# Sample attention and setup of a decoder step: eight key buffers, values issued by GpSimd, turns of x moved forward

## The chip, the core and the metric

The kernel runs on one core of a Trainium2 chip. The core has five engines, each with its own instruction queue: TensorE (PE) multiplies and transposes, VectorE (DVE), ScalarE (ACT) and GpSimd (POOL) work elementwise, SyncE (SP) issues transfers. Sixteen DMA engines move the bytes; they are fed from SP's and ACT's hardware queues and from GpSimd's software queue. Engines wait for one another by semaphores, which here are all written by hand. The metric is the device time of one execution, in microseconds.

## The reference

One inference step of a hybrid decoder layer, for a prompt of 256 tokens and for 8 samples of 8 new tokens, each with a past of 1024 tokens that lies in a paged cache (8 pages of 128 tokens per sample, page numbers in `page_table`). Cut to what matters here:

```
mod = silu(c) @ w_ada + b_ada                 # 6 x 2048 modulation values, 9 rows of c
h   = x * (1 + sc1) + sh1
q, k, v, u, ga, gb = split(h @ w_in)
past_k = cache_k[page_table];  past_v = cache_v[page_table]     # samples only
att = stick_breaking(q, [past_k, k], [past_v, v])   # 8 heads of 128:
      z = q.k * scale + bias;  w = exp(log_sigmoid(z) + sum of later log_sigmoid(-z));  out = w @ v
y_s = glu(gelu(S5(u)));  merged = sigmoid(ga)*(att @ w_att) + sigmoid(gb)*(y_s @ w_ssm)
x   = LN(alpha*x + (1+g1)*(merged @ w_out));  then a convolutional FFN and a second LN
```

Outputs are y, the new k and v rows, and the final states. The large products are done as three products of split operands each.

## The kernel before, in words

*Setup.* All activations stand transposed, 128 channels on the partitions and 320 tokens along them. `w_ada` comes in units of 1 MB through a ring of four slots (`ring`). Four units make a block of 512 modulation values; PE reads a unit (line 888) and adds 1 to `unit_done`, on which SP waits before it reloads the slot (line 339 sends, line 441 issues). After four units ACT copies the block to rows, and PE turns them (line 897); DVE adds the bias (line 1510). Blocks 0 to 7 are done ahead of the projections; 24 blocks are done in all. Between the blocks PE turns other inputs (line 862) into four PSUM banks, from which DVE copies them (line 1481): parameters (`setup[1:4]`), the S5 matrices b and c (`setup[4:12]`), and x (`setup[12:28]`, three matmuls each). DVE meanwhile does a chain of small steps for the S5 coefficients; a table `pieces` says after how many of them it turns to the next block, and `tiles(q)` modulates four tiles of x (h = x * scale + shift, lines 1516 to 1520), which need that quarter's blocks and x.

*Attention.* A pass of the loop `attend(i)` works on two samples: it flips the keys of sample i (eight pages, each eight transposes, line 977; ACT and DVE copy the halves to `kTp`, two buffers) and scores them (line 992, one score per two pages), and it finishes sample j = i - 1. To this end it turns j's scores (line 1002), computes the scores of a prompt head and of the new keys (`head_scores`, lines 1011 to 1015), then DVE and ACT do softplus, PE sums (lines 1022 to 1028, the last with GpSimd's running sums `sR`, line 742), DVE and ACT make the weights, and PE multiplies them with the values (`outputs`, lines 1033 to 1045; its last matmul signals `pv_rows`). PE's order in a pass: flip 0, score of j, flip 1, turn and head scores, flip 2, score, flips 3 and 4, score, sums, flips 5 and 6, score, outputs, flip 7, turn of the outputs.

*Who issues.* SP issues both keys and values (lines 500, 503, 506). For each page it reads the page number from SBUF into a register (line 488). Key pages have three slots (`KSLOTS`); page p waits until the page that was in its slot has been flipped. Values have eight buffers and are loaded for sample j during pass j + 1, after `pv_rows` of the sample before. GpSimd stages a head's keys, its values and the sample's new keys (`kh`, `vh`, `k_new`, lines 729 to 732) for `head_scores`, then `q_cols` (line 735), then `sR`. Its stores of u, v and k rows ahead of the loop (lines 713 and 714) signal `u_stored`, `v_stored`, `k_stored`; `vnew`, the sample's new value rows, is read back from the stored rows.

## Time and profile before

| | |
|---|---|
| three runs | 2502.19, 2503.74 (median), 2507.70 us |
| the profiled execution | 2507.43 us, span 2505.8 us, mean granted clock 0.927 |
| busy | PE 88%, DVE 48%, ACT 30%, GpSimd 12% of the span |
| chain that ended last | PE 74%, DMA 9%, DVE 8%, SP's queue 3% |
| data moved | 462 MB, mean 184 GB/s |
| waits of PE for w_ada units (line 888) | 51.1 us |
| waits of PE for key pages (line 977) | 47.2 us |

The span is the time from the first to the last instruction on the core. A wait is the idle time of an engine ahead of an instruction, with what ended it. "PEq", "SPq", "POOLq" are the sequencers of the engines, which handle registers and issue transfers; their work is not counted as busy. Times of one execution are used for durations, and the runs' median for the kernel.

### The profile page before, as it was taken

What the parts mean: (1) busy time and instruction counts of PE and PEld (TensorE: products, weight loads), DVE (VectorE), ACT (ScalarE), POOL (GpSimd) and SP (SyncE); (2) the same over time, 40 slices, a digit from 0 to 9 for tenths busy, and PEclk for the clock granted to TensorE, in tenths of its full rate; (3) what the DMA queues carried; (4) which work ended last, traced back from release to release, by engine and by line L of the source; (5) the groups of instructions that cost most, each with busy time, mean ns of one, the idle gap of its engine ahead of it and who ended that gap; (6) DMA issues with size and microseconds to landing.
All of it is one profiled execution on the core that took longest, in us unless ns stands there. A gap on an engine that the chain in (4) does not pass through costs nothing.

```text
span 2505.8 us, 42632 instructions
## 1 busy us (share of the span) xinstructions
PE 2208.5 (88%) x15405; PEld 1993.2 (80%) x15405; DVE 1201.1 (48%) x1794; ACT 741.8 (30%) x945; POOL 305.9 (12%) x588
## 2 busy tenths in 40 slices
PE   3779999999987777815899969999999999999996
PEld 1358888888875554614799959999999999999995
DVE  1843333222234444270665466664566456546665
ACT  0022232223214433002323235432333233333323
POOL 0025455000011111102000020000011001001102
PEclk9679999999988888657899988999999999999999
DMA  9778888878757666304567623545554455365441
GB/s 280 284 254 262 273 274 264 273 244 250 249 196 285 255 254 232 112 20 144 160 195 211 159 76 101 151 126 154 158 150 130 139 168 151 112 174 151 126 126 55
DMA packets 585906, 462.08 MB, mean 184 GB/s; under 512 B 16978, under 2 KB 511538, under 8 KB 585506
## 3 DMA queue, kind: packets, MB, share of 16 engines
q1 hardware_dynamic: 574539, 436.68, 57.2%
q0 software_dynamic: 4672, 15.44, 1.8%
q10 hardware_dynamic: 6624, 9.02, 1.1%
q8 instruction: 43, 0.70, 0.1%
q14 instruction: 28, 0.23, 0.0%
HBM read 437.51 MB, written 23.58 MB: 184 GB/s over the span
## 4 chain that ended last, share of the span: by engine, by line
PE 74%; DMA 9%; DVE 8%; SPq 3%; issue 3%; ACT 2%; POOL 1%; DVEq 0%; ACTq 0%; POOLq 0%
PE bank L936 20%; PE bank L938 20%; PE bank L937 20%; DMA ring<-in_w_ada 6%; PE bank L888 3%; DMA kpage<-in_cache_k 2%; DVE wL L1504 2%; PE bank L1042 1%; PE bank L1113 1%; PE bank L977 1%; SPq L488 1%; PE bank L992 1%; PE bank L862 1%; PE bank L1173 1%; PE bank L1169 1%
## 5 line engine op out<-in xcount | busy, mean ns | idle before, releaser
L936 PE MATMUL bank<-hH,wH 128*128 128x320 f32 x2432 | 764.5, 314 | 25.9 <-DVE hL L1961 17.3
L938 PE MATMUL bank<-hH,wL 128*128 128x320 f32 x2432 | 755.0, 310 | 0.0
L937 PE MATMUL bank<-hL,wH 128*128 128x320 f32 x2432 | 755.0, 310 | 0.0
L936 PEld LDWEIGHTS bank<-hH,wH 128*128 128x128 f32 x2432 | 459.2, 189 | 86.8 <-issue 76.1
L1499 DVE TENSOR_TENSOR wL<-ring,wH 128x2048 fp32r<-128x2048 f32 (+3 forms) x208 | 391.5, 1882 | 266.3 <-ACT wH L1222 266.2
L937 PEld LDWEIGHTS bank<-hL,wH 128*128 128x128 f32 x2432 | 460.0, 189 | 0.0
L938 PEld LDWEIGHTS bank<-hH,wL 128*128 128x128 f32 x2432 | 459.8, 189 | 0.0
L1222 ACT ACTIVATE wH<-ring 128x2048 fp32r<-128x2048 f32 (+3 forms) x208 | 330.0, 1587 | 384.0 <-PE bank L938 379.1
L1504 DVE TENSOR_TENSOR wL<-pring,wH 128x2048 fp32r<-128x2048 f32 x64 | 173.2, 2708 | 383.9 <-ACT wH L1227 383.9
L936 PE MATMUL bank<-fH,wH 128*128 128x320 f32 x704 | 220.1, 313 | 11.3 <-DVE fL L1994 11.3
L937 PE MATMUL bank<-fL,wH 128*128 128x320 f32 x704 | 219.5, 312 | 0.0
L938 PE MATMUL bank<-fH,wL 128*128 128x320 f32 x704 | 219.3, 312 | 0.0
L888 PE MATMUL bank<-ring,c_cols 128*32 128x512 f32 x768 | 118.6, 705 | 51.1 <-DMA ring<-in_w_ada 51.1
L936 PEld LDWEIGHTS bank<-fH,wH 128*128 128x128 f32 x704 | 133.8, 190 | 12.4 <-DVE fL L1994 12.4
L937 PEld LDWEIGHTS bank<-fL,wH 128*128 128x128 f32 x704 | 134.0, 190 | 0.0
L938 PEld LDWEIGHTS bank<-fH,wL 128*128 128x128 f32 x704 | 133.9, 190 | 0.0
L977 PE MATMUL bank<-ident,kpage 128*128 128x128 f32 x512 | 79.1, 307 | 53.8 <-DMA kpage<-in_cache_k 47.2
L977 PEld LDWEIGHTS bank<-ident,kpage 128*128 128x128 f32 x512 | 65.7, 159 | 72.1 <-DMA kpage<-in_cache_k 27.6
L1227 ACT ACTIVATE wH<-pring 128x2048 fp32r<-128x2048 f32 x64 | 121.8, 1904 | 0.0
L830 POOL COPY rows_out<-ext 128x2 f32 x88 | 17.0, 193 | 783.7 <-ACT ext L1443 783.7
L1443 ACT ACTIVATE ext<-bank 128x256 f32<-128x256 f32 x88 | 34.0, 386 | 224.6 <-PE bank L938 221.6
L1701 DVE COPY kTp<-bank 128x512 f32<-128x512 f32 x64 | 44.2, 690 | 114.7 <-PE bank L992 68.9
(384 smaller groups left out, 2756.0 us busy)
## 6 DMA issues: line engine op xcount, KB each, us to landing
ring<-in_w_ada SPq DMA_DIRECT2D x96, 1024.0 KB, 9.8
ring<-in_w_up SPq DMA_DIRECT2D x88, 1024.0 KB, 5.7
pring<-in_w_in SPq DMA_DIRECT2D x64, 1024.0 KB, 7.6
kpage<-in_cache_k SPq DMA_DIRECT2D x64, 512.0 KB, 5.5
vpage<-in_cache_v SPq DMA_DIRECT2D x64, 512.0 KB, 5.7
ring<-in_w_down SPq DMA_DIRECT2D x32, 768.0 KB, 4.7
ring<-in_w_down SPq DMA_DIRECT2D x32, 640.0 KB, 4.4
ring<-in_w_out SPq DMA_DIRECT2D x16, 1024.0 KB, 5.8
```

Of the source, the lines that this page charges most:

```text
L488: return ds(sp.value_load(pages[0:1, ds(i * PAGES + p, 1)], min_val=0, max_val=n_phys - 1), 1)
L888: last = t.matmul(bank[2][k * QUAD:(k + 1) * QUAD, :], c_cols[:, unit * UNITS + k, :], wide(ring[s])[:, k, :], start=(unit == 0), stop=(un ...
L936: t.matmul(acc, a[:, k, :], high[:, k, :], start=(k == 0), stop=False)
L937: t.matmul(acc, a[:, k, :], low[:, k, :], start=False, stop=False)
L938: last = t.matmul(acc, b[:, k, :], high[:, k, :], start=False, stop=(k == K - 1))
L977: last = t.transpose(bank[flip_banks[p % 2][h // 4]][:, (h % 4) * P:(h % 4 + 1) * P], kpage[p % KSLOTS][:, h * HD:(h + 1) * HD], ident[:])
L1222: a.activation(wH[cc % 2][:, 0:K, :], ring[cc][:, 0:K, :], ACT.Copy).then_inc(S["hi_done"], 1)
L1227: a.activation(wH[e][:], pring[e][:], ACT.Copy).then_inc(S["hi_done"], 1)
L1443: a.activation(ext[cc][:, 2:2 + NP], b[:, 0:NP], ACT.Copy).then_inc(S["conv_ev"], 1)
L1499: v.tensor_tensor(wL[cc % 2][:, 0:K, :], ring[cc][:, 0:K, :], wH[cc % 2][:, 0:K, :].bitcast(F32), SUB)\
L1504: v.tensor_tensor(wL[e][:], pring[e][:], wH[e][:].bitcast(F32), SUB).then_inc(S["split_done"], 1)
L1701: v.tensor_copy(kTp[p % 2][:, 0:4, :].rearrange("p h k -> p (h k)"), bank[2 * (p % 2)][:]).then_inc(S["kt_dve"], 1)
```

## The change: more key buffers, another issuer, another order of the setup

It does four things. (1) `KSLOTS` becomes 8: each key page of a sample has its own buffer, five of them where the projections' operand `h` stood. Page p of sample i waits only until page p of sample i - 1 has been flipped; the page in the last buffer, which lies over the token-major values, waits in addition for `v_stored`. (2) SP issues keys alone. The values and `vnew` are issued by GpSimd, at the end of its part of a pass, for sample i, after `pv_rows` of sample i - 1 (for the first sample after the stores of v and k). GpSimd reads the page numbers itself. (3) In the setup the parameters' turns stand ahead of block 0, all sixteen turns of x behind block 0, and those of b and c behind block 2 rather than 3; the table of DVE's pieces and the places of `tiles` follow. (4) The ring's `unit_landed` semaphores are merged with `ring_landed`; the later rounds count from 24 instead of 0.

The core of the diff:

```diff
-KSLOTS = 3
+KSLOTS = PAGES
@@ buffers
-    kpage = [at(f"kpage{i}", [P, AW], o) for i, o in enumerate((r_split, r_split + 4096, r_vtok + 2 * AW * 4))]
+    kpage = [at(f"kpage{i}", [P, AW], o) for i, o in enumerate((*range(r_h, r_h + 5 * AW * 4, AW * 4), r_split, r_split + 4096, r_vtok + 2 * AW * 4))]
@@ ring
-        return (n - GLU) // RING
+        return (n - GLU) // RING + MODS * UNITS
-                sp.dma_start(wide(ring[s]), ...).then_inc(unit_landed[s], 16)
+                sp.dma_start(wide(ring[s]), ...).then_inc(ring_landed[s], 16)
@@ SP, attend
-                values = ((), (), (0, 1), (2, 3), (4, 5), (6, 7), (), ())
                 for p in range(PAGES):
-                    if front:
-                        here = page(i, p)
-                        if not back and p == 2:
-                            sp.wait_ge(S["v_stored"], 32)
-                        sp.wait_ge(S["k_flipped"], i * PAGES + (last_in_slot(p) + 1 + KSLOTS))
-                        sp.dma_start(kpage[p % KSLOTS][:], ...)
-                    if back and p == KSLOTS - 1:
-                        sp.wait_ge(S["pv_rows"], j + 1)
-                        sp.dma_start(vnew[:], ...)
-                    if back:
-                        for n in values[p]:
-                            sp.dma_start(vpage[n][:], ...)
+                    here = page(i, p)
+                    if first and p == PAGES - 1:
+                        sp.wait_ge(S["v_stored"], 32)
+                    sp.wait_ge(S["k_flipped"], i * PAGES + (p + 1))
+                    sp.dma_start(kpage[p][:], ...)
@@ GpSimd, end of attend
+                if front:
+                    if back:
+                        pool.wait_ge(S["pv_rows"], j + 2)
+                    else:
+                        pool.wait_ge(S["pages_landed"], 16)
+                        pool.wait_ge(S["v_stored"], 32)
+                        pool.wait_ge(S["k_stored"], 32)
+                    pool.dma_start(vnew[:], ...).then_inc(S["vnew_landed"], 16)
+                    for n in range(PAGES):
+                        here = ds(pool.value_load(pages[0:1, ds(i * PAGES + n, 1)], min_val=0, max_val=n_phys - 1), 1)
+                        pool.dma_start(vpage[n][:], cv[here]...).then_inc(vpage_landed[n], 16)
@@ PE, setup
-            ada_block(0)
             turn(setup[1:4], ...)
+            ada_block(0)
+            turn(setup[12:28], ...)
             ada_block(1)
-            turn(setup[12:20], ...)
             ada_block(2)
-            turn(setup[20:28])
-            ada_block(3)
             turn(setup[4:12], ...)
-            for n in range(4, 2 * UNITS):
+            for n in range(3, 2 * UNITS):
                 ada_block(n)
@@ DVE, setup
-                if n == 1:
-                    read_turns(setup[12:20])
+                if n == 0:
+                    read_turns(setup[12:28])
                 if n == 2:
-                    read_turns(setup[20:28])
-                    tiles(0)
-                if n == 3:
                     read_turns(setup[4:12])
                     dve.wait_ge(S["flips_read"], flips[0])
-                    tiles(1)
-                if n == 5:
-                    tiles(2)
+                if n % 2:
+                    tiles(n // 2)
-            pieces = {20: 1, 40: 2, 60: 3, 74: 4, 84: 5}
+            pieces = {24: 0, 44: 1, 60: 2, 68: 3, 76: 4, 84: 5}
```

GpSimd, the end of the attention loop's body before: the last running sums (`sR`), then the branch back to the staging of `kh`, `vh` and `k_new`:

```order
L742 TENSOR_TENSOR sR<-sR,sS 128x64 [waits own_pool]
L78 REGISTER_ALU
L742 TENSOR_TENSOR sR<-sR,sS 128x64 [waits own_pool]
L749 REGISTER_ALU
L749 COMPARE_AND_BRANCH
```

and after, from the last running sum of the body to its second value page:

```order
L722 TENSOR_TENSOR sR<-sR,sS 128x64 [waits own_pool]
L729 REGISTER_ALU
L734 ISA [waits pv_rows]
L734 DMA vnew<-out 8x1024
L736 ISA
L736 TENSOR_LOAD pages
L736 ISA x2
L737 ISA
L737 DMA vpage_114<-in_cache_v 128x1024
L736 ISA
L736 TENSOR_LOAD pages
L736 ISA x2
```

The staging rows at the body's start are the same (lines 709 to 715 after), but `vnew` and eight value pages now stand between the sums and the branch back to them.

SP, two key pages of a pass before (`kpage_122` to `kpage_124` are the three slots), with the first value page behind them:

```order
L500 ISA [waits k_flipped]
L500 DMA kpage_124<-in_cache_k 128x1024
L503 ISA [waits pv_rows]
L503 DMA vnew<-out 8x1024
L488 ISA
L488 TENSOR_LOAD pages
L488 ISA x2
L506 ISA
L506 DMA vpage_114<-in_cache_v 128x1024
```

and after, the third and fourth key page:

```order
L488 ISA [waits k_flipped]
L488 DMA kpage_124<-in_cache_k 128x1024
L479 ISA
L479 TENSOR_LOAD pages
L479 ISA x2
L487 REGISTER_ALU
L488 ISA [waits k_flipped]
L488 DMA kpage_125<-in_cache_k 128x1024
```

`vnew` and the value pages have left SP's queue, and the fourth page has a buffer of its own.

PE, around block 0 of the setup, before (`ring_68` is the fourth slot, `pr`, `prw`, `prd` and `a_raw` the parameters):

```order
L888 MATMUL bank<-ring_68,c_cols 32x512 x3
L897 MATMUL bank<-add_up,ada_rows 128x9 [waits ada_mod,ada_copied]
L897 MATMUL bank<-add_up,ada_rows 128x9 x3
L862 MATMUL bank<-ident,pr 128x128 [waits params_landed]
L862 MATMUL bank<-ident,pr 128x128
L862 MATMUL bank<-ident,prw 128x88 x3
L862 MATMUL bank<-ident,prd 128x8
```

and after:

```order
L881 MATMUL bank<-ring_68,c_cols 32x512 x3
L890 MATMUL bank<-add_up,ada_rows 128x9 [waits ada_mod,ada_copied]
L890 MATMUL bank<-add_up,ada_rows 128x9 x3
L855 MATMUL bank<-ident,xrows 128x128 [waits flips_read,x_landed]
L855 MATMUL bank<-ident,xrows 128x128
L855 MATMUL bank<-ident,xrows 128x64
```

The parameters' turns have gone ahead of the block, and the first turn of x stands behind it, where 15 more follow.

## Rows read from the trace of the kernel before

**Rows 1.** The page: the chain that ended last, by engine.

```profile
PE 74%; DMA 9%; DVE 8%; SPq 3%; issue 3%; ACT 2%; POOL 1%; DVEq 0%; ACTq 0%; POOLq 0%
```

**Rows 2.** Stretches of the setup: us, then busy (count) by engine, PEclk, DMA, GB/s.

```profile
60.00:70.00 10.00, 10.00 (x41) 5.07 (x44) 5.29 (x16) 0.30 (x1) 0.00 (x0) 0.50 0.31 116
...
90.00:100.00 10.00, 7.59 (x59) 5.30 (x61) 9.43 (x21) 0.00 (x0) 0.00 (x0) 0.53 0.40 148
...
110.00:120.00 10.00, 7.30 (x32) 2.57 (x36) 9.52 (x43) 0.60 (x1) 0.00 (x0) 0.50 1.05 385
```

**Rows 3.** PE in order of time, setup: start, us, line, out<-in, idle before.

```profile
42.74 1.88 PE L897 MATMUL bank<-add_up,ada_rows 128*128 128x9 f32 x8 [2.55 <-ACT ada_rows L1248]
...
56.33 1.93 PE L888 MATMUL bank<-ring,c_cols 128*32 128x512 f32 x8 [3.28 <-DMA ring<-in_w_ada]
...
60.78 7.36 PE L862 MATMUL bank<-ident,xrows 128*128 128x128 f32 x24
...
75.45 4.62 PE L862 MATMUL bank<-ident,xrows 128*128 128x128 f32 x24
...
142.69 1.94 PE L888 MATMUL bank<-ring,c_cols 128*32 128x512 f32 x8 [0.78 <-DMA ring<-in_w_ada]
```

**Rows 4.** Stretches of the sample attention, one pass each.

```profile
834.00:866.00 32.00, 24.92 (x274) 17.07 (x274) 13.42 (x27) 13.11 (x20) 3.85 (x12) 0.89 0.70 266
...
866.00:899.00 33.00, 26.66 (x274) 18.45 (x274) 13.49 (x27) 13.21 (x21) 3.85 (x12) 0.84 0.66 250
```

**Rows 5.** PE in order of time, one pass of the attention.

```profile
854.65 1.05 PE L1045 MATMUL bank<-vnew,se 8*32 8x512 f32 x4
...
862.00 0.55 PE L1011 MATMUL bank<-projT,k_new 128*8 x16
...
863.24 1.04 PE L977 MATMUL bank<-ident,kpage 128*128 128x128 f32 x8
...
867.53 1.97 PE L977 MATMUL bank<-ident,kpage 128*128 128x128 f32 x8 [2.24 <-DMA kpage<-in_cache_k]
...
887.36 1.05 PE L1045 MATMUL bank<-vnew,se 8*32 8x512 f32 x4
```

**Rows 6.** The chain in the same pass: SP, start us, us, line.

```profile
859.92 0.34 SPq L506
...
860.39 0.26 SPq L488
...
861.10 0.33 SPq L506
```

**Rows 7.** The chain in the last pass: start us, us, line.

```profile
984.23 0.98 PE bank L1045 x4
...
989.53 0.48 PE bank L1011 x16
...
1010.27 1.00 PE bank L1045 x4
```

**Rows 8.** PE in order of time, the first two passes.

```profile
764.88 0.55 PE L1011 MATMUL bank<-projT,k_new 128*8 x16
...
789.59 1.05 PE L1045 MATMUL bank<-vnew,se 8*32 8x512 f32 x4
```

**Rows 9.** GpSimd in order of time, the same stretch.

```profile
738.13 0.53 POOL L714 DMA_DIRECT2D out<-kstage  x1
...
786.27 0.40 POOL L729 COPY kh<-projT 128x256 f32 x1 [9.98 <-PE bank L1034]
...
787.18 0.24 POOL L732 COPY k_new<-projT 128x64 f32 x1
```

**Rows 10.** Line 683 at 210 to 216 us: ns min/median/max, first and last start.

```profile
L683 POOLq MOVE gates_d<-gate x2: 29/34/38, 213.3 to 214.0; - x2
...
L683 POOL DMA_DIRECT2D gates_d<-gate x2: 542/544/547, 213.9 to 214.6; - x2
```

**Rows 11.** DMA issues: KB each, us to landing.

```profile
out<-kstage POOLq DMA_DIRECT2D x1, 256.0 KB, 6.0
```

More of the change, by code:

```diff
@@ L274, in hybrid_step @@
     ring_landed = [sem(f"ring_landed{i}") for i in range(RING)]
-    unit_landed = [sem(f"unit_landed{i}") for i in range(RING)]
     gate_stored, gate_landed = ([sem(f"{n}{i}") for i in range(4)] for n in ("gate_stored", "gate_landed"))
@@ L328, in wide @@
         return t[:].rearrange("p k c -> p (k c)").rearrange("p (k c) -> p k c", c=BLOCK)
-    def last_in_slot(p):
-        return p - KSLOTS if p >= KSLOTS else max(range(p, PAGES, KSLOTS)) - PAGES
     def alone(eng):
@@ L440, in load_unit @@
                 alone(sp)
-                sp.dma_start(wide(ring[s]), w_ada_d[unit][:, :, ds(block_no * BLOCK, BLOCK)]).then_inc(unit_landed[s], 16)
+                sp.dma_start(wide(ring[s]), w_ada_d[unit][:, :, ds(block_no * BLOCK, BLOCK)]).then_inc(ring_landed[s], 16)
             def load_proj(n, s, column):
@@ L746, in attend @@
                             ins.then_inc(S["s_r"], 1)
+                if front:
[5 more added lines that the diff above has]
+                        pool.wait_ge(S["k_stored"], 32)
+                    pool.dma_start(vnew[:], vs[ds(i, 1)].rearrange("b t c -> (b t) c")).then_inc(S["vnew_landed"], 16)
+                    for n in range(PAGES):
+                        here = ds(pool.value_load(pages[0:1, ds(i * PAGES + n, 1)], min_val=0, max_val=n_phys - 1), 1)
+                        pool.dma_start(vpage[n][:], cv[here].rearrange("n t c -> (n t) c")).then_inc(vpage_landed[n], 16)
+            cv = cache_v[0].rearrange("n t h d -> n t (h d)")
+            vs = v_sample[0].rearrange("b t h d -> b t (h d)")
             attend(0, back=False)
@@ L881, in ada_unit @@
             def ada_unit(s, landed, block_no, unit):
-                pe.wait_ge(unit_landed[s], landed)
+                pe.wait_ge(ring_landed[s], landed)
                 if unit == 0:
@@ L905, in _ @@
             pe.wait_ge(S["c_ready"], 1)
+            turn(setup[1:4], {0: lambda: pe.wait_ge(S["params_landed"], 9 * 16), 2: lambda: pe.wait_ge(S["ssm_landed"], 5 * 16)})
             ada_block(0)
-            turn(setup[1:4], {0: lambda: pe.wait_ge(S["params_landed"], 9 * 16), 2: lambda: pe.wait_ge(S["ssm_landed"], 5 * 16)})
+            turn(setup[12:28], {0: lambda: pe.wait_ge(S["x_landed"], 32)})
             ada_block(1)
-            turn(setup[12:20], {0: lambda: pe.wait_ge(S["x_landed"], 32)})
             ada_block(2)
-            turn(setup[20:28])
-            ada_block(3)
             turn(setup[4:12], {0: lambda: pe.wait_ge(S["ssm_landed"], 11 * 16)})
-            for n in range(4, 2 * UNITS):
+            for n in range(3, 2 * UNITS):
                 ada_block(n)
@@ L972, in flip @@
                 def flip(p):
-                    pe.wait_ge(kpage_landed[p % KSLOTS], i * (16 * len(range(p % KSLOTS, PAGES, KSLOTS))) + 16 * (p // KSLOTS + 1))
+                    pe.wait_ge(kpage_landed[p], i * 16 + 16)
                     pe.wait_ge(S["kt_dve"], i * PAGES + (p + 1))
@@ L976, in flip @@
                     for h in range(HEADS):
-                        last = t.transpose(bank[flip_banks[p % 2][h // 4]][:, (h % 4) * P:(h % 4 + 1) * P], kpage[p % KSLOTS][:, h * HD:(h + 1) * HD], ident[:])
+                        last = t.transpose(bank[flip_banks[p % 2][h // 4]][:, (h % 4) * P:(h % 4 + 1) * P], kpage[p][:, h * HD:(h + 1) * HD], ident[:])
                     last.then_inc(S["k_flipped"], 1)
@@ L1653, in _ @@
             assert not pieces
-            block(6)
-            block(7)
-            tiles(3)
+            with_block(6)
+            with_block(7)
             def split_ahead(i, n0, cc, next_ks, own_ks):
```

14 lines of the change are left out of this document (3 added, 11 removed).

## The prediction

> **What bounds the kernel now.** I read the page first. PE carries 74% of the chain of waits and DMA 9% [rows 1]. The change touches none of the long projection and feed-forward stages in which PE is full; it touches two stages in which PE waits, so I looked only there: the setup (start to about 157 us) and the sample attention (738 to 1011 us).
>
> In the setup the table by stretches shows a core that wants bytes: at 110 to 120 us the DMA engines are full at 385 GB/s. In two stretches they are not: at 60 to 70 us their share is 0.31, at 90 to 100 us it is 0.40 [rows 2]. The list of PE's work says what PE did at 60 to 68 us: eight turns of x (24 matmuls), while the ring of four w_ada slots stood full and unread [rows 3]. A slot is reloaded only once PE has read it. The second hole is the b and c turns behind block 3.
>
> In the attention one pass per sample takes about 32 us. PE is busy 24.9 to 26.7 us of it, and the DMA share is 0.66 to 0.70 [rows 4]: neither is the bound alone. PE's list of one pass shows where the rest goes: waits for key pages, such as 2.24 us ahead of a flip [rows 5]. SP's list of the same pass gives the cause: SP issues sixteen pages one after another, 1.18 us each (861.10 - 859.92), of which 0.34 is the DMA itself [rows 6], and a key page stands behind the value pages and behind a wait for one of three slots.
>
> **Keys: a buffer each.** The eight slots let SP issue page p of sample i+1 as soon as page p of sample i is flipped. SP then issues 8 x 1.18 = 9.4 us of a pass, a pass ahead. The flips' waits for pages go. That by itself is a gain, but what is late next must be asked: the chain from the head's scores to the value rows.
>
> **The chain in a pass.** I call t0 the end of the value rows (pv_rows) and h the start of the head's scores. In the last pass, which has no keys to flip, the chain stands bare: h = 989.53, pv_rows at 1011.27, so 21.74 us for scores, softplus, sums and outputs [rows 7]. In the pass of rows 5 it is 888.41 - 862.00 = 26.4 us, with waits for keys in it; in the first 790.64 - 764.88 = 25.76 us [rows 5, 8]. With the keys there, I take 22.3 us, near the bare one; the 0.6 us are for flips 5 and 6 and a score that stand between sums and outputs. Bounds 21.7 and 25.8.
>
> **Values: on GpSimd.** The order list shows nine DMAs with eight reads of page numbers behind the sums of a pass, ahead of the branch, and the copies of kh, vh and k_new behind them in the next pass. The first of the nine waits for pv_rows. Before, the copies ran as soon as the prompt's output was done, at 786.27, before pv_rows at 790.64 [rows 8, 9]. Now the head's scores, which need all three copies, wait for nine issues. So h - t0 is no longer 6.3 us (862.00 - 855.70) or 4.3 us (989.53 - 985.21) [rows 5, 7], but GpSimd's time.
>
> That time: the trace of before has no page number read by GpSimd. What it has: SP's work on one page apart from the DMA, 1.18 - 0.34 = 0.84 us [rows 6]; and GpSimd's store with an address in a register, where the register move is at 213.3, the DMA starts at 213.9, and the next move stands at 214.0, behind that start [rows 10]. So GpSimd's sequencer does not prepare the next transfer while one is handed over; some 0.57 us of hand-over are added to the register work, while the 0.54 us of generation lie beside it. A page then costs 0.84 + 0.57 = 1.41 us. Sum: 0.7 until vnew starts, 8 x 1.41 = 11.3 until the last page's DMA starts, 0.58 for it, 1.15 for the copies (786.27 to 787.42, [rows 9]), 0.3 for the branch and signals: 14.0 us. Bounds: if the register work were hidden wholly behind 0.58 us of generation, 7.4 us; if all three parts were serial, 8 x 1.95 and so 18.3 us. I take 14.0, since rows 10 show the order of hand-over and register work twice, in every pass of that loop.
>
> Page numbers are read on SP in 0.26 us [rows 6]. The Trainium skill (DMA: Bandwidth & Descriptors, Latency and other measured facts) gives a floor of about 600 ns for such a load; SP's rows disagree, and no run shows GpSimd's. By it a page would cost 0.34 us more and the total below some 22 us more; the sum does not use it.
>
> **The sum, against the profiled execution (2507.43 us, span 2505.8).** A pass: 14.0 + 22.3 = 36.3 us, against (985.21 - 790.64) / 6 = 32.43 us [rows 7, 8]; six passes between the first and the last pv_rows of the loop: +23.2 us. Last pass: 36.3 against 1011.27 - 985.21 = 26.06: +10.2 us. First pass: its values now wait for the stored rows of k, which land at 738.13 + 6.0 = 744.1 or a little later [rows 9, 11]; with 14.0 and some sharing of DMA h is 759 us instead of 764.88, and pv_rows 759 + 22.3 = 781.3 instead of 790.64: -9.3 us. That is what full key slots give at the start. Attention: +24.1 us.
>
> PE waits at the head's scores for some 9 us of each pass. In rows 5 a flip takes 1.97 us behind a wait of 2.24 us, where the one at 863.24 takes 1.04, and the clock of these passes is 0.84 to 0.89 [rows 4]. A longer wait will give a slow start to each chain; flips and scores then lie beside DVE's and ACT's softplus, so I keep this as up to +1 us a pass in the range and not in the sum.
>
> **The setup.** The parameter turns go ahead of block 0, where PE waits for the first unit anyway: 0. The x turns (16) go behind block 0's turn, which ends at 44.6 [rows 3]. They take 2 x 4.62 = 9.2 us at the full clock, 2 x 7.36 = 14.7 at the slower, so PE is back at 54 to 59 us. The last unit of block 1 landed at 56.3 before [rows 3] and lands a little sooner now, with nothing queued behind it: a new hole of 1 to 9 us, I take 6. It replaces the holes of 6.9 and 6.0 us [rows 2]; of the b and c turns, now behind block 2, I leave 1 us, as DVE reads them at once and four loads are under way. Gain 12.9 - 7 = 6 us, bounds -12 and +2. Block 7's last unit, at 142.69 before [rows 3], ended the stage, not DVE's steps, and those begin earlier too, so I take DVE for no bound. One set of semaphores for the ring costs nothing, the waits are the same.
>
> Total: +24.1 - 6 = +18.1 us: 2525.5 profiled. The three runs' median is 2503.74, 3.7 below the profiled execution; on that scale 2521.8, I say 2522.
>
> **Rivals.** With x for h - t0, attention's difference is 6(x - 10.13) + (x - 3.76) + (x - 23.34) = 8x - 87.9 us, so it changes sign at x = 11.0, and with the setup's 6 us at 11.7: at 1.1 us a page. That is the point from which each side holds.
>
> *GpSimd overlaps (faster).* The register work runs while the last DMA is handed over: 0.84 us a page, x = 9.5, 8x - 87.9 = -12, setup -6: 2486. Bare generation, x = 7.4, gives -28.7 - 6: 2469. For it: a store without register work is through in 0.53 us [rows 9], so generation itself leaves room. Against it: the order of hand-over and move in [rows 10].
>
> *GpSimd slower than I think (much slower).* All serial or a dearer page number: x = 18.3, +58.5 - 6: 2556. For it: nothing in the rows is as long. The Trainium skill (SBUF — State Buffer, the "DVE blocks DMA" trap) says that DVE's two-port operations lock GpSimd out while it writes descriptors. The two generations in rows 10 took 0.54 us each and show no such wait; the chance of this rival would hold without the rule.
>
> *The setup does not gain.* If the x turns run at the slower clock the new hole is as long as both old ones; the total is +24 to +26, 2528 to 2530. It lies inside the likeliest range.
>
> *Both sides cancel.* x between 11 and 12.3: within 5 us of 2503.7. A matter of 0.15 us a page, not of a mechanism.
>
> **How the numbers follow.** Likeliest 0.57, own range 2511 to 2538 (x 13 to 15.5 is -8 to +12, the clock up to +8, the setup 4 either way, not all together). Overlap 0.27: 2470 to 2498. Much slower 0.10: above 2538. Cancelled 0.06. The range from 2482 to 2541 leaves out the faster part of the overlap and most of the much slower case, under 0.1 each. Faster or slower by over 0.2% (5 us, about what a measurement of this kernel can tell from no change): 0.28 and 0.66.
>
> **What would show it.** In the profile after: no wait of a flip for a key page; PE (or its weight load) waiting for k_new or kh from GpSimd at the head's scores, 7 to 9 us a pass; value page DMAs on GpSimd 1.4 us apart; passes of 36 us; the setup's last unit near 136 us. I am wrong if the pages are 0.9 us apart and passes fall under 32 us, or if PE waits at the outputs for value pages, whose landing (about 6 us on that queue, [rows 11]) I hold hidden behind the 22 us chain.

## The result, and the profile after

| | before | after |
|---|---|---|
| median | 2502.97 us (2501.57 to 2507.70, 4 runs) | 2537.23 us (2533.50 to 2540.79, 4 runs) |
| ratio | | 1.013, 95% interval 1.0112 to 1.0147 |
| the profiled execution | 2507.43 us, span 2505.8 | 2538.02 us, span 2536.5 |
| end of the attention (last value rows) | 1011.27 us | 1036.93 us |

The kernel is 1.3% slower. The prediction had the direction, and 2522 us; the time came out 15 us above that and 0.8 us below the upper end of the likeliest range (2511 to 2538). One of eleven executions of one experiment (values behind the staging) took 6684.07 us; it counts in no ratio, and without it that kernel's median would be 2499.22 instead of 2499.31 us. Line numbers are lower after: the flips are line 968, the head's scores 1002, the last value rows 1036.

The page first: the chain by engine, where GpSimd and its sequencer (3% together) stand in the place of SP's queue and of part of the DMAs [rows 1], and the issues of values, with KB and median us to landing.

```profile
PE 74%; DVE 7%; DMA 7%; issue 4%; ACT 2%; POOL 2%; SPq 1%; ACTq 1%; POOLq 1%; DVEq 0%
...
vpage<-in_cache_v POOLq DMA_DIRECT2D x64, 512.0 KB, 8.1
```

A stretch of one pass, to set beside [rows 4]: us, busy (count) of PE, PEld, DVE, ACT, POOL, then PEclk, DMA share and GB/s. TensorE does the same work in 36 us that it did in 32; no engine is full, and the DMA engines are no busier than before.

```profile
820.00:856.00 36.00, 25.05 (x270) 18.13 (x270) 13.40 (x26) 12.80 (x19) 8.58 (x21) 0.86 0.66 234
```

PE's list of one pass, from its first value rows on, answers to [rows 5]: start us, duration, line, out<-in, idle time before and what ended it.

```profile
892.14 1.05 PE L1036 MATMUL bank<-vnew,se 8*32 8x512 f32 x4
...
905.55 1.08 PE L1002 MATMUL bank<-projT,k_new 128*8 x16 [7.14 <-POOL k_new L712]
...
913.97 1.06 PE L968 MATMUL bank<-ident,kpage 128*128 128x128 f32 x8 [1.24 <-ACT kTp L1306]
915.98 1.08 PE L983 MATMUL bank<-kTp,q_cols 128*32 128x128 f32 x32 [0.95 <-DVE kTp L1686]
916.99 0.27 PE L1013 MATMUL bank<-sS,later 8*8 8x64 f32 x2
917.19 0.91 PE L1014 MATMUL bank<-pS,later 128*128 128x384 f32 x2
```

The waits for key pages are gone and one wait for GpSimd's `k_new` is there instead. The list of PE's waits over the attention (line, us in total, times, longest):

```profile
PE bank L1002 <- POOL k_new L712: 54.9, 8, 8.0
```

It is 3.9 us in the first pass, 7.1 to 7.2 in six passes and 8.0 in the last.

GpSimd's list of a pass shows what it did in those 7 us. Its first issue starts when the value rows end; the staging starts when the ninth is through.

```profile
858.09 0.54 POOL L734 DMA_DIRECT2D vnew<-out  x1 [13.01 <-PE bank L1036]
859.32 0.57 POOL L737 DMA_DIRECT2D vpage<-in_cache_v  x1 [0.69 <-issue]
...
867.93 0.53 POOL L737 DMA_DIRECT2D vpage<-in_cache_v  x1 [0.69 <-issue]
868.46 0.41 POOL L709 COPY kh<-projT 128x256 f32 x1
...
869.39 0.24 POOL L712 COPY k_new<-projT 128x64 f32 x1
```

The pages stand 1.23 us apart, (867.93 - 859.32) / 7. The chain of waits takes one such page apart (start us, us, what). The read of the next number starts with the generation of the transfer before and lies beside it (0.32, under the name of the page); some 0.37 us of small register steps follow (895.45 to 895.82, the longest 0.16, L736), and then 0.49 in which the sequencer records nothing. I call that the hand-over of the transfer; it fits the 0.52 us a page that remain where no number is read (fixed value pages, below). Only then come the next generation and the next read.

```profile
895.13 0.32 POOL vpage L737
...
895.48 0.16 POOLq L736
...
895.82 0.49 issue
896.31 0.05 POOLq L736
896.36 0.32 POOL vpage L737
```

The value rows end at 782.58, 820.00, 857.41, 893.19, 928.96, 964.77, 1000.57 and 1036.93 us: six passes of 36.33 us on the mean (32.43 before), and a last one of 36.36 (26.06 before). The six are not alike: two take 37.4 us and four 35.8.

The setup gained nothing. The last unit of block 7 starts at 142.65 us (142.69 before, [rows 3]). PE's list has the sixteen turns of x in one piece, then all four units of block 1, read one behind the other without a wait:

```profile
43.45 14.66 PE L855 MATMUL bank<-ident,xrows 128*128 128x128 f32 x48
58.05 5.37 PE L881 MATMUL bank<-ring,c_cols 128*32 128x512 f32 x32
...
142.65 1.94 PE L881 MATMUL bank<-ring,c_cols 128*32 128x512 f32 x8 [0.78 <-DMA ring<-in_w_ada]
```

and the stretches show where the holes of [rows 2] went, to 50 to 60 us (DMA share 0.09) and 80 to 90 us (0.46):

```profile
50.00:60.00 10.00, 10.00 (x39) 4.60 (x43) 6.03 (x17) 0.00 (x0) 0.00 (x0) 1.00 0.09 23
...
80.00:90.00 10.00, 10.00 (x84) 7.26 (x87) 9.33 (x17) 0.00 (x0) 0.00 (x0) 0.56 0.46 161
```

### The profile page after: what moved, and what is told of

Read it like the earlier page. It is cut to its first block, busy times and chain, and to the rows that moved or that the text cites. A ratio compares the mean times of both kernels' runs of the same rounds, so it can differ in the third digit from the quotient of the medians.

```text
span 2536.5 us, 42622 instructions
## 1 busy us (share of the span) xinstructions
PE 2215.6 (87%) x15405; PEld 1994.3 (79%) x15405; DVE 1200.3 (47%) x1794; ACT 740.4 (29%) x945; POOL 343.8 (14%) x661
## 4 chain that ended last, share of the span: by engine, by line
PE 74%; DVE 7%; DMA 7%; issue 4%; ACT 2%; POOL 2%; SPq 1%; ACTq 1%; POOLq 1%; DVEq 0%
PE bank L927 20%; PE bank L929 20%; PE bank L928 20%; DMA ring<-in_w_ada 4%; PE bank L881 3%; DVE wL L1495 1%; PE bank L1033 1%; PE bank L1104 1%; PE bank L855 1%; PE bank L1164 1%; POOL vpage L737 1%; PE bank L1160 1%; PE bank L983 1%; POOLq L736 1%; ACTq L1205 1%
## 5 line engine op out<-in xcount | busy, mean ns | idle before, releaser
L927 PE MATMUL bank<-fH,wH 128*128 128x320 f32 x704 | 218.7, 311 | 11.3 <-DVE fL L1979 11.3
L927 PEld LDWEIGHTS bank<-fH,wH 128*128 128x128 f32 x704 | 132.8, 189 | 12.4 <-DVE fL L1979 12.4
L968 PE MATMUL bank<-ident,kpage 128*128 128x128 f32 x512 | 73.3, 294 | 18.0 <-ACT kTp L1306 12.2
```

The source lines that it names most:

```text
L927: t.matmul(acc, a[:, k, :], high[:, k, :], start=(k == 0), stop=False)
L968: last = t.transpose(bank[flip_banks[p % 2][h // 4]][:, (h % 4) * P:(h % 4 + 1) * P], kpage[p][:, h * HD:(h + 1) * HD], ident[:])
```

## The experiments

My theory was that GpSimd's nine issues ahead of the staging set the pass, and that the setup's hole had only moved. Its rivals: the key buffers, the traffic or the software queue as such lengthen the pass. Eleven kernels were run, each against the kernel before, whose median was 2505.24, 2503.74 and 2504.44 us in the three sets.

| kernel | median us | ratio to before, 95% interval | mean of six passes, us |
|---|---|---|---|
| before | 2502.97 | 1 | 32.4 |
| after | 2537.23 | 1.0130 (1.0112 to 1.0147) | 36.3 |
| setup only | 2507.84 | 1.0020 (1.0007 to 1.0033) | 32.1 |
| after, values on SP | 2481.30 | 0.9900 (0.9880 to 0.9920) | 30.7 |
| before, values on GpSimd | 2546.94 | 1.0175 (1.0154 to 1.0195) | 35.8 |
| after, values behind the staging | 2499.31 | 0.9979 (0.9968 to 0.9990) | 30.2 |
| after, fixed value pages | 2495.13 | 0.9971 (0.9952 to 0.9989) | 30.3 |
| after, two reads | 2571.80 | 1.0269 (1.0242 to 1.0295) | 40.6 |
| after, turns interleaved | 2528.48 | 1.0087 (1.0063 to 1.0111) | 35.8 |
| after, both copies ahead | 2545.02 | 1.0150 (1.0123 to 1.0177) | 37.4 |
| after, one copy ahead | 2531.62 | 1.0101 (1.0077 to 1.0125) | 35.3 |
| values on SP, both copies ahead | 2472.15 | 0.9857 (0.9827 to 0.9887) | 27.6 |
| the same, turns interleaved | 2460.41 | 0.9814 (0.9788 to 0.9840) | 27.9 |

The last column is a sixth of the time from the first value rows to the seventh, in the profiled execution.

**Setup only.** The kernel before with part (3) of the change, the order of the setup; the semaphores of the ring stay as they were.

```diff
-            ada_block(0)
-            turn(setup[1:4], ...)
+            turn(setup[1:4], ...)
+            ada_block(0)
+            turn(setup[12:28], ...)
             ada_block(1)
...
```

> The kernel before with the new order of the setup alone: the turns of parameters and x moved forward, key pages, values and attention as before. Theory 1 (the setup is bound by its transfers, and the hole in them only moved): block 7 of the projection ends at 142.7 us as in both traces, the projections at most 2 us earlier, and the whole within 2 us of before (2501 to 2505 us by before's 2503). Theory 2 (the move does pay some 6 us, and the attention lost 31 rather than 26 in the changed kernel): 2497 us. Theory 3 (the move costs time further on, and so is part of the 5 us that the changed kernel loses behind the attention): 2507 us or more.

Measured: 0.2% slower, 0.07 to 0.33%, that is 2 to 8 us where 6 us of gain were forecast. Theory 2 is out. The median of 2507.84 us is 2.6 above that of before in this set: just outside theory 1's 2 us, and inside theory 3's "2507 or more". In its profiled execution the attention ends 5.8 us earlier than before (1005.47 us) and the stretch behind it is 3.6 us longer (1498.1 and 1494.5 us), so theory 3 stays open; more on that stretch at the end.

**Values on SP.** The changed kernel, with the loads of values back on SP's queue behind key 6 of the pass.

```diff
+                    if back and p == PAGES - 1:
+                        sp.wait_ge(S["pv_rows"], j + 1)
+                        sp.dma_start(vnew[:], ...)
+                        for n in range(PAGES):
+                            sp.dma_start(vpage[n][:], cv[page(j, n)]...)
...
-                    for n in range(PAGES):
-                        here = ds(pool.value_load(...), 1)
-                        pool.dma_start(vpage[n][:], ...)
```

> The changed kernel with its eight key buffers and new setup, but with the values issued by SyncE again (behind key 6 of the pass, after the end of the value rows), so that GpSimd goes from the end of a pass straight to kh, vh and k_new. Theory 1 (nine issues on GpSimd at 1.23 us a page stand ahead of that staging, and these 12.4 us plus a chain of 23.4 set the pass of 36.3): the head scores start 5 to 6 us after the value rows, bound by TensorE's own flips, a pass is 28.4 to 30, the attention some 50 us shorter than in the changed kernel and 20 to 28 shorter than before: 2475 to 2487 us. Theory 2 (the passes are long because 8.4 MB of keys and values go through the DMA engines, whoever issues them: at the 362 GB/s of the fullest window a pass takes 23 us, and the values now start later against the keys): the products of the values wait for the last pages, a pass is 32 to 36, and the time is 2505 to 2537.

PE's list of a pass:

```profile
814.72 1.05 PE L1037 MATMUL bank<-vnew,se 8*32 8x512 f32 x4
...
820.92 0.85 PE L1003 MATMUL bank<-projT,k_new 128*8 x16
...
828.38 1.06 PE L969 MATMUL bank<-ident,kpage 128*128 128x128 f32 x8 [2.85 <-ACT kTp L1307]
830.40 1.94 PE L984 MATMUL bank<-kTp,q_cols 128*32 128x128 f32 x32 [0.95 <-DVE kTp L1687]
832.26 0.38 PE L1014 MATMUL bank<-sS,later 8*8 8x64 f32 x2
832.57 1.65 PE L1015 MATMUL bank<-pS,later 128*128 128x384 f32 x2
...
845.36 1.05 PE L1037 MATMUL bank<-vnew,se 8*32 8x512 f32 x4
```

The head's scores start 820.92 - 815.77 = 5.2 us after the value rows, with no wait. The pass is 30.7 us with the same bytes, and no product waits for a value page: traffic does not set it. This kernel is 1% faster than before. The time was met, the pass was not: 30.7 us where 28.4 to 30 were expected, since 25.5 us from the head's scores to the value rows are more than the 23.4. The sums start 11.3 us behind the head's scores (832.26 - 820.92), as in the changed kernel (11.4), after the same kind of waits: a flip waits 2.85 us for ScalarE's copy of page 2, and the score behind it 0.95 for VectorE's copy of page 3. The excess comes behind that: the score takes 1.94 instead of 1.08 us, and the sums 5.2 (to 837.50) instead of 3.0, the first large one 1.65 instead of 0.91: TensorE runs at the lower rate there. (The 362 GB/s of theory 2 are not the fullest stretch: from 865 to 875 us the changed kernel moved 413 GB/s, at which the bytes of a pass take 20 us.)

**Values on GpSimd alone.** The kernel before with only the issuer changed: GpSimd issues the values where the changed kernel does, SP issues keys alone, into three slots.

```diff
-                    if back:
-                        for n in values[p]:
-                            sp.dma_start(vpage[n][:], ...)
+                    pool.wait_ge(S["pv_rows"], j + 2)
+                    pool.dma_start(vnew[:], ...)
+                    for n in range(PAGES):
+                        here = ds(pool.value_load(...), 1)
+                        pool.dma_start(vpage[n][:], ...)
```

> The kernel before with one part of the change: GpSimd reads the values' page numbers and issues them, at the place where the changed kernel does. Three key buffers and the old setup stay. Theory 1 (GpSimd's nine issues set the start of the head scores): the pass is as in the changed kernel, 36 to 37 us, the last one too, and the time 2534 to 2545 us, slower than before by itself. Theory 2 (the eight key buffers cost the time, by keys that all start at once beside the values): passes near the 32.4 us of before and 2500 to 2510 us.

PE, from the value rows to the head's scores:

```profile
829.12 1.05 PE L1045 MATMUL bank<-vnew,se 8*32 8x512 f32 x4
...
842.55 1.08 PE L1011 MATMUL bank<-projT,k_new 128*8 x16 [5.92 <-POOL k_new L719]
```

842.55 - 830.17 = 12.4 us, the same figure as in the changed kernel, with three slots and the old setup. This one part costs 1.75%; its 2546.94 us is just above the expected 2534 to 2545, though its passes are a little shorter than the expected 36 to 37 (35.8, the last 34.8). With three slots PE still waits 16.8 us for key pages in the attention, and the first value rows end at 794.3 instead of 782.6 us.

**Values behind the staging.** The same nine issues on the same queue, at another place of GpSimd's order.

```diff
                     g.tensor_copy(q_cols[:, :, 0:ST], ...).then_inc(S["q_staged"], 1)
+                if back:
+                    pool.wait_ge(S["pv_rows"], j + 1)
+                    pool.dma_start(vnew[:], vs[ds(j, 1)]...)
+                    for n in range(PAGES):
+                        here = ds(pool.value_load(...j * PAGES + n...), 1)
+                        pool.dma_start(vpage[n][:], ...)
```

> The changed kernel with the same nine issues on GpSimd's queue, moved by some instructions: in each pass behind kh, vh, k_new and the q columns instead of ahead of them (they load the values of the sample whose rows end the same pass). Theory 1 (the place in GpSimd's order decides, not the price of the issues nor the queue): the head scores start 5 to 6 us after the value rows, the values are issued in the 12 us behind them, and a pass takes 29 to 32 us (the values that land late, or the softmax's multiply that stands behind the issues, take a part): 2478 to 2505 us. Theory 2 (the queue that GpSimd issues on is slow by itself, landings of 8 us and up to 18): the products of the values wait for pages, a pass stays at 35 us or more, and the time at 2530 or above.

GpSimd's list, where the pages are still 1.22 us apart, and `k_new` is done before the value rows end (PE starts the last matmuls of that pass at 878.45):

```profile
854.60 0.56 POOL L721 DMA_DIRECT2D vpage<-in_cache_v  x1 [0.70 <-issue]
...
863.16 0.53 POOL L721 DMA_DIRECT2D vpage<-in_cache_v  x1 [0.69 <-issue]
...
876.07 0.24 POOL L712 COPY k_new<-projT 128x64 f32 x1
```

A pass is 30.2 us and the kernel 0.2% faster than before, 38 us below the changed one. The price of an issue is the same; the place decides. The expected time was met near its upper end: the first value rows end at 790.4 us, 8 us later than in the changed kernel, since the first values are now issued in the first pass and not ahead of it. PE waits for them at the products:

```profile
783.65 5.80 PE L1031 MATMUL bank<-vpage,se 128*32 128x512 f32 x32 [6.39 <-DMA vpage<-in_cache_v]
```

**Fixed value pages.** No number is read on GpSimd.

```diff
-                        here = ds(pool.value_load(...), 1)
-                        pool.dma_start(vpage[n][:], cv[here]...)
+                        pool.dma_start(vpage[n][:], cv[8 * n:8 * n + 1]...)
```

> The changed kernel with the values' page numbers written into the program (pages 0, 8, 16, ... of the cache), so that GpSimd issues the same nine transfers at the same place without reading a number: this leaves out the choice of the value pages, and the output is not the reference's. Theory 1 (each page costs GpSimd 1.23 us because its number is read only once the transfer before is handed over): the pages stand 0.53 to 0.56 us apart, the head scores start 7 us after the value rows where they started 12.4 after them, and a pass falls from 36.3 to 30.5 to 32.5 us: 30 to 46 us less than the changed kernel, 2491 to 2507. Theory 2 (the nine hand-overs on the software queue are the price, and the reading is small): less than 12 us gained, 2525 or above.

**Two reads.** One more read ahead of each page.

```diff
+                        pool.value_load(pages[0:1, ds(i * PAGES + n, 1)], ...)
                         here = ds(pool.value_load(pages[0:1, ds(i * PAGES + n, 1)], ...), 1)
```

> The changed kernel, with each value page's number read twice by GpSimd before its transfer is issued. Theory 1: the second read adds its 0.29 us and the register work around it of some 0.15 to 0.3 to each of eight pages, 3.5 to 4.7 us to the start of the head scores of each of seven or eight passes, and TensorE has nothing to fill them: 28 to 38 us more than the changed kernel, 2565 to 2575. Theory 2 (something else than GpSimd's issues sets the pass, so that time added there is hidden): 2537 to 2545.

GpSimd's list with fixed pages (eight issues in 4.19 us, 0.52 each), and then that with two reads (1.79 us apart):

```profile
872.95 0.53 POOL L734 DMA_DIRECT2D vnew<-out  x1 [14.49 <-PE bank L1035]
873.47 4.19 POOL L736 DMA_DIRECT2D vpage<-in_cache_v  x8
877.65 0.42 POOL L709 COPY kh<-projT 128x256 f32 x1
```

```profile
870.86 0.56 POOL L738 DMA_DIRECT2D vpage<-in_cache_v  x1 [1.25 <-issue]
...
883.39 0.53 POOL L738 DMA_DIRECT2D vpage<-in_cache_v  x1 [1.25 <-issue]
```

The three kernels form a scale: 0.52, 1.23 and 1.79 us a page give passes of 30.3, 36.3 and 40.6 us and 2495.13, 2537.23 and 2571.80 us. A first read costs a page 0.71 us, a second 0.56. The 34.6 us that the second reads add are what eight passes of eight pages at 0.56 us make (35.8), so nearly all of this time stands on the path. With fixed pages the head's scores start 6.7 us after the value rows (7 expected). Theory 1 holds in both; with fixed pages the spacing (0.52) and the pass (30.3) came out just below what it gave (0.53 to 0.56, 30.5 to 32.5). What stays open: with fixed pages the median is 14 us above that of the values on SP, though the passes are no longer; the profiled executions stand the other way round (2489.20 and 2493.43 us), so they do not show why.

**Both copies ahead.** A test of the chain that came out too long in the changed kernel.

```diff
@@ ScalarE, softplus
                     own.mark(a.activation(se[:], se[:], ACT.Exp))
+                    if front:
+                        read_page(2)
                     act.wait_ge(S["p_exp_in"], j + 1)
@@ VectorE, ahead of softplus
                     read_page(2)
+                    read_page(3)
```

> The changed kernel with two copies of turned key pages moved forward: ScalarE copies its half of page 2 between the two exponentials of the softplus instead of behind its logarithms, and VectorE copies its half of page 3 ahead of its own part of the softplus. The issues on GpSimd stay. Theory 1 (from the head scores to the value rows a pass took 23.4 to 25.0 us where 22.3 were forecast, because the flip of page 4 and the second score wait for these copies while the sums stand behind them): the sums start at 30 instead of 32 after the value rows of the pass before, a pass is 1.5 to 2.5 us shorter, and the time 2520 to 2526. Theory 2 (the wait is hidden behind the softplus, which ends at about the same time): no change against the changed kernel, 2535 to 2540.

Theory 1 was wrong in this form: passes of 37.4 us and 2545.02 us. ScalarE's list of a pass:

```profile
874.60 0.68 ACT L1316 ACTIVATE se<-se 128x576 f32<-128x576 f32 x1 [10.67 <-DVE se L1698]
877.16 0.60 ACT L1306 ACTIVATE kTp<-bank 128x512 f32<-128x512 f32 x1 [1.88 <-PE bank L983]
877.66 0.52 ACT L1320 ACTIVATE pe__137<-pe__137 128x384 f32<-128x384 f32 x1
```

The copy of page 2 needs the buffer that the first score reads, and that score ended only at 877.1: TensorE had stood idle for 7 us and did flip and score in 1.92 and 1.94 us, not 1.04 and 1.08. ScalarE stood 1.88 us between its exponentials, and the softplus came late by as much. The sums (882.67 us) start 24.2 us after the value rows (858.52) where they took 23.8 in the changed kernel (916.99 - 893.19; no row shows the 32 of the expectation), and inside them PE waits 0.95 us more, for GpSimd's `sR`.

**One copy ahead.** VectorE's copy of page 3 alone.

```diff
@@ VectorE, ahead of softplus
                     read_page(2)
+                    read_page(3)
```

> The changed kernel with one copy moved: VectorE copies its half of page 3 ahead of its part of the softplus, in the time in which it waits for ScalarE's logarithm; ScalarE's order stays as it is. Theory 1 (with both copies moved the passes were 37.4 us, because ScalarE's copy of page 2 stood between the exponentials and had to wait for the first score, at 1.2 GHz, and held up the softplus by 2 us; the sums otherwise wait for the second score, and that for this copy): the second score starts 0.9 us earlier, and with it the sums; a pass of 35 to 35.8, and 2528 to 2536 in all. Theory 2 (the copies themselves, moved ahead, delay the softplus): passes above 36.5 us and 2540 or more.

Passes of 35.3 us (36.3 in the changed kernel) and 2531.62 us: inside theory 1. The sums start 22.8 us after the value rows (877.21 - 854.42), 1.0 earlier. Pass against pass, the copy is worth 0.7 us: four passes take 35.1 us, where four of the changed kernel take 35.8. The rest of the mean comes from the changed kernel's two passes of 37.4 us; in the one at 820 us the second score and the first large sum took 1.61 and 1.65 us instead of 1.08 and 0.91. Why TensorE is slow in these two passes and not in the others is not shown.

**Values on SP, both copies ahead.** The two edits that failed together on the changed kernel, on the one whose TensorE does not stand idle.

```diff
@@ the kernel with the values on SP, with both edits of the copies
+                        read_page(2)
...
+                    read_page(3)
```

> The changed kernel with the values issued by SyncE (so that GpSimd's staging is done before a pass ends) and with both copies moved forward, ScalarE's half of page 2 between the exponentials and VectorE's half of page 3 ahead of its softplus. With the values on SyncE alone a pass was 30.7 us. Theory 1 (the copy of page 2 costs the softplus 2 us only where TensorE has stood idle and does the first score at 1.2 GHz; here it has not, and the score ends 0.4 us before ScalarE comes to the second exponential): the sums start 2 us earlier, a pass is 27.5 to 29 us, the time 2460 to 2472. Theory 2 (the copies delay the softplus here too): passes of 30.7 or more, 2481 or above.

PE's list of a pass; the sums now start 822.09 - 807.78 = 14.3 us after the value rows, where they took 832.26 - 815.77 = 16.5 with the values on SP alone.

```profile
820.63 1.08 PE L984 MATMUL bank<-kTp,q_cols 128*32 128x128 f32 x32 [2.08 <-ACT kTp L1307]
822.09 0.27 PE L1014 MATMUL bank<-sS,later 8*8 8x64 f32 x2 [0.38 <-DVE pS L1713]
```

Passes of 27.6 us, as expected, and 2472.15 us, just above the 2460 to 2472. Of the 3.0 us a pass 2.2 are the earlier sums; most of the rest is that they run faster (4.3 us from first to last instead of 5.2). The same edit costs 8 us in one kernel and gives 9 in the other: ScalarE waits 0.19 us for the first score here, and waited 1.88 there.

**Turns interleaved.** The changed kernel, with two turns after each unit of blocks 1 to 3 in place of sixteen and eight in one piece; VectorE's table and the places of `tiles` follow.

```diff
-            turn(setup[12:28], ...)
-            ada_block(1)
-            ada_block(2)
-            turn(setup[4:12], ...)
+            between = {1: setup[12:20], 2: setup[20:28], 3: setup[4:12]}
+            for n in range(1, 2 * UNITS):
+                for u in range(UNITS):
+                    ada_unit(u, n * 16 + 16, n, u)
+                    if n in between:
+                        turn(between[n][2 * u:2 * u + 2], ...)
+                ada_turn(n)
```

> The changed kernel with another order of the setup: the 24 turns of x, b and c are no longer done in one piece, but two after each of the twelve units of blocks 1 to 3, so that the weights' buffers come free evenly. Theory 1 (the setup gained nothing because 16 turns in a row hold the ring for 14.7 us and leave the DMA engines at a share of 0.09 for 10 us, where the hole of before stood later): no stretch of 10 us below a share of 0.6 between 50 and 120 us, block 7 ends 5 to 10 us earlier than 142.7, and the time is 2527 to 2533. Theory 2 (block 7 is bound by VectorE's preparation or by something else than the weights): block 7 ends within 2 us of 142.7, and the time is 2535 to 2540.

The stretches, and the first product behind the setup, which started at 156.61 us in the changed kernel:

```profile
50.00:60.00 10.00, 10.00 (x40) 4.43 (x39) 2.95 (x6) 1.88 (x2) 0.00 (x0) 1.00 1.05 367
...
80.00:90.00 10.00, 6.68 (x42) 3.05 (x41) 9.22 (x25) 0.42 (x1) 0.00 (x0) 0.50 0.61 208
...
152.79 0.61 PE L929 MATMUL bank<-hH,wH 128*128 128x320 f32 x1 [7.57 <-DVE wL L1497]
```

The hole at 50 to 60 us is filled, the one at 80 to 90 us only in small part (0.61 where it was 0.46), and the projections start 3.8 us earlier; the expected 5 to 10 us at this point were too much. The median is 8.8 us lower than that of the changed kernel, in another set of runs. Not all of it need be the setup's: in the profiles 3.2 us are gained up to the first value rows (779.37 and 782.58), and 3.0 more because no pass takes 37.4 us.

**All together.** The kernel above with both copies ahead, with this setup.

```diff
@@ values on SP, both copies ahead, and then
+                        turn(between[n][2 * u:2 * u + 2], ...)
```

> All that the runs so far point to, together: eight key buffers, values issued by SyncE, the turns of x, b and c two by two between the units of the setup, and both copies moved forward. If the parts add up (the interleaved turns gave 9 us, the values on SyncE 56 us against the changed kernel): 9 us below the kernel with the values on SyncE and the two copies alone, so 2451 to 2463, or 2472 where the copies gain nothing. If the shorter setup only moves a wait to the products that follow it: within 3 us of that kernel.

Measured: 2460.41 us, 0.9814 of before (0.9788 to 0.9840), 11.7 us below the same kernel without it. In these two profiles the first product behind the setup starts 10.1 us earlier (147.84 and 157.97), where the pair above differed by 3.8: the interleaving gains in both pairs, by an amount that varies. This version is faster than the kernel before by 1.9% and than the changed one by 3.0% (2460.41 / 2537.23).

## Why the prediction was right, and where it was off

*The mechanism* was the one named: the first of nine issues waits for `pv_rows`, the staging stands behind them, and the head's scores behind the staging. The waits for key pages went, the wait for `k_new` came at 7.1 to 8.0 us in all passes but the first, and no product waited for a value page. Moving the issues (values behind the staging) took the loss away at the same price per issue.

*The price of a page*, 1.41 us, was too high: 1.23 measured. Read, register work and hand-over do stand one behind the other, and generation lies beside them, as [rows 10] had it; but the hand-over is 0.49 and not 0.57 us, and read and register work on GpSimd are 0.74 (1.23 - 0.49) and not the 0.84 of SP. So h - t0 was 12.4 us and not 14.0. The Trainium skill (DMA: Bandwidth & Descriptors, Latency and other measured facts) has about 600 ns for a load into a register; GpSimd's 64 loads took 0.289 us at the median, so its price would have missed by more.

```profile
L736 POOLq TENSOR_LOAD <-pages x64: 285/289/504, 747.6 to 1009.9; - x64
```

The Trainium skill's "DVE blocks DMA" trap (SBUF — State Buffer) does not show either: the 64 issues of value pages took 0.53 to 0.57 us each in the changed kernel. No run here varies what VectorE does beside them, so none tests the rule.

*The chain* from the head's scores to the value rows, 22.3 us, was too short: 23.4 in four passes, 25.0 in two, 24.1 in the last. That 36.3 us for a pass was right is luck: one term was 1.6 us too long and the other 1.6 too short on the mean. What the chain lacked was first TensorE's clock after the wait, which the prediction named and left out of the sum. The last pass shows it alone, as no keys are in it. The chain of waits after:

```profile
1012.86 0.56 PE bank L1002 x16
1013.41 1.15 PE bank L1005 x2
1014.57 0.44 PE bank L1006 x2
...
1030.68 5.27 PE bank L1033 x32
```

and that before, where the head's scores start at 989.53 [rows 7]:

```profile
990.01 0.63 PE bank L1014 x2
990.64 0.23 PE bank L1015 x2
...
1006.70 3.57 PE bank L1042 x32
```

The scores take 2.15 instead of 1.34 us and the value products 5.27 instead of 3.57: 2.5 us more for the same matmuls. The granted clock was 0.62 at 1011 to 1037 us after, and 0.80 at 985 to 1011 us before. The second part, with keys, is the order: the sums stand on PE's queue behind flip 4 and the second score, which wait for copies behind the softplus; one copy moved forward let the sums start 1.0 us earlier. Where neither is there (values on SP, both copies ahead), the chain takes 22.35 us (812.93 to 835.28), the forecast figure.

*The last pass* was forecast at 36.3 and took 36.36, by the same two errors. *The first* was to gain 9.3 us and gained 8.1, of which 1.9 us had come about ahead of the attention (GpSimd's last memset there is at 725.34 instead of 727.27). Its head's scores start at 759.04 us where 759 was forecast, by luck again. The stored rows of k were taken to land at 744.1 us; the store is issued at 736.20 but takes 10.9 us to land, not 6.0, and GpSimd begins its issues only then, and is through with them sooner than forecast:

```profile
747.66 0.56 POOL L734 DMA_DIRECT2D vnew<-out  x1 [10.68 <-DMA out<-kstage]
```

The attention without the 1.9 us: +27.6 instead of +24.1 us.

*The setup* is the step that failed: 6 us of gain forecast, with its last unit near 136 us, and none came; that unit starts at 142.65. The first product behind the setup starts at 156.61 us (156.66 before), the projections end 1.9 us earlier, and in the timed runs the setup alone costs 0.2%. The new hole was taken as 6 us, but the turns of x ran at the slower rate, 14.66 us, for 0.305 us a matmul, as [rows 3] showed for the same work before, and the b and c turns kept theirs (two stretches of 3.8 and 3.6 us), where I had left 1 us. By the measure that gave 12.9 us for the holes of before (10 us less the share) the new ones are 9.1 and 5.4 us, where 6 and 1 were put. That case stood inside the range as "the setup does not gain". The interleaved turns show that the hole was real.

*Behind the attention* the span after has 5.0 us more than before (1499.6 and 1494.5 us from the last value rows to the end), in code that is the same. TensorE is busy 1342.1 us of it in both. Of the 5.0 us, 4.4 stand in three of its waits: 1.7 more for `Pt` and 1.4 more for `ytk`, both transfers, and 1.3 more for ScalarE's `xT`. Over the eleven experiments this stretch took 1495 to 1506 us, so one profile of each kernel cannot tell it from scatter; but that of the kernel before is the shortest of all thirteen, so whether the change lengthens it stays open. In the profiles the terms add up: 3.5 in the attention, 4.1 in the setup and the projections, 5.0 behind: together 12.6, against 2538.02 - 2525.5 = 12.5 us. The median missed by 15.4 us (2537.23 - 2521.8), 2.9 more, because it was put 3.7 us below the profiled execution, as before, and lay 0.8 below it.

*The rivals.* Overlap would have had pages 0.84 us apart; they are 1.23 apart. All serial, 1.95, is out as well. The point from which the change loses was given as 1.1 us a page: with 0.52 us it won 0.3%, with 1.23 it lost 1.3%: both on the side where the point has them. Its size is not right: with fixed pages x is 6.7 us and 8x - 87.9 would be -34 us, while the attention ended 19.4 us earlier than before (991.84 and 1011.27); the chain of 22.3 us in that sum took 23.6 there on the mean.

## What to carry to other kernels

Transfers that an otherwise idle engine issues are not free if something short that others need stands behind them on its queue; price the whole batch (here 9 issues, 12 us with the staging behind them) and put it behind the short work. An issue whose address is read from memory costs GpSimd more than twice a fixed one. A wait on TensorE can cost more than its length, since matmuls behind it can run at the lower clock (2.5 us more in the last pass here), and a copy moved forward helps only if what it waits for is done by then.

## What the hardware showed that I had not expected

- GpSimd does not read a number or prepare an address while it hands a transfer over: 0.52 us a page without a read, 1.23 with one, 1.79 with two. The generation (0.53 us) does lie beside the next read.
- The recorded granted clock was 1.00 at 43 to 58 us, while the turns of x took 0.305 us a matmul; at 75 us before, the same turns took 0.19 us (4.62 for 24, [rows 3]). With the interleaved turns the column says 1.00 up to 70 us, while a unit takes 1.93 us until 69 us and 1.06 from 70 us on. Early in this program that column does not say how fast TensorE runs; the durations do.
- A value page landed 5.5 to 5.7 us after its issue at the median where SP issued it. On GpSimd's queue the time went with how closely the pages were issued: 9.7 us at 0.52 us apart, 8.1 at 1.23 (10.1 with three key slots), 6.3 at 1.79. No product waited for one in the changed kernel.
